# Router logits of token tile 0 ahead of the transposes of token tile 1, and in another PSUM bank

### Which function is being tuned?

```python
for i in range(DEPTH):                       # DEPTH = 2
    ...                                      # conv, SSD and attention mixers, x += ... @ w_out
    x = x + memory_cross_attention(...)
    h = rms_norm(x, ffn_norm_g[i])
    if i % 2 == 0:
        y = swiglu(h, ffn_w_gate[j], ffn_w_up[j], ffn_w_down[j])       # D_FF = 2816
    else:
        y = moe_swiglu(h, moe_w_router[j], moe_w_gate[j], moe_w_up[j], moe_w_down[j])
    x = x + y

def moe_swiglu(h, w_router, w_gate, w_up, w_down):
    logits = hf @ w_router                   # (256, 1024) @ (1024, 8)
    top_v, top_i = lax.top_k(logits, TOP_K)  # TOP_K = 2
    gates = softmax(top_v)
    ...                                      # sort by expert, run each block, add gates * y
```

### What was edited?

The logits go into a helper, `router_logits(tt)`, which does nothing in layer 0. Tile 0's transposes are followed by the wait for the PA banks' readers, the wait for the router's weights, tile 0's 16 logit matmuls, and then tile 1's transposes; tile 1's 16 logit matmuls come after the wait for its copies. The order of the waits and transposes changes in both layers. The logits land in PA[3] instead of PV[2], and VectorE reads them there.

```diff
--- before.py
+++ after.py
@@ -763,11 +763,23 @@
             project(1)
             released[14] = released[15] = v_full, nv[0]
 
-            for tt in range(NT):
-                normed_transposes(2, tt)
+            def router_logits(tt):
+
+                if L % 2:
+                    for k in range(KT):
+                        last = pe.matmul(PA[3][:, tt * N_EXP:(tt + 1) * N_EXP], HT[:, k, tt * P:(tt + 1) * P],
+                                         wr[:, k, :], start=(k == 0), stop=(k == KT - 1))
+                    if tt == NT - 1:
+                        last.then_inc(*router_full.up())
+
+            normed_transposes(2, 0)
             a_taken()
+            pe.wait_ge(in_ffn, 32)
+            router_logits(0)
+            normed_transposes(2, 1)
 
             pe.wait_ge(*v_free(L, nv[0]))
+            router_logits(1)
             if L % 2 == 0:
                 pe_dense(pe, L)
             else:
@@ -832,13 +844,6 @@
 
         def pe_moe(pe, L):
             M = L // 2
-            pe.wait_ge(in_ffn, 32)
-
-            for tt in range(NT):
-                for k in range(KT):
-                    last = pe.matmul(PV[2][:, tt * N_EXP:(tt + 1) * N_EXP], HT[:, k, tt * P:(tt + 1) * P],
-                                     wr[:, k, :], start=(k == 0), stop=(k == KT - 1))
-            last.then_inc(*router_full.up())
 
             pe.wait_ge(*mask_ready(M, 1))
             for at, pairs in ((0, [(tri_s, 0)]), (8, [(tri_s, 1), (ones, 0)]), (16, [(ones, 0), (ones, 1)])):
@@ -1831,7 +1836,7 @@
 
 
             dve.wait_ge(*router_full(M, 1))
-            step(v.tensor_copy(rin[:, :, 0:N_EXP], PV[2][:, 0:NT * N_EXP].rearrange("p (t e) -> p t e", t=NT)))
+            step(v.tensor_copy(rin[:, :, 0:N_EXP], PA[3][:, 0:NT * N_EXP].rearrange("p (t e) -> p t e", t=NT)))
             for tt in range(NT):
                 note(v.max(m8[:, tt, :], rin[:, tt, 0:N_EXP]))
             noted()
```

### What did one profiled run look like?

How to read it: one execution, slowest core, us unless ns; L and a number is a source line. 1 busy time by engine, 2 the same in 40 slices (tenths; PEclk the granted TensorE clock), 3 DMA queues, 4 the chain that set the end, 5 groups by cost and what they waited for, 6 DMA issues and landing times.

```text
span 1469.3 us, 22914 instructions
## 1 busy us (share of the span) xinstructions
PE 1379.6 (94%) x8814; PEld 1179.1 (80%) x8814; DVE 1025.6 (70%) x1539; ACT 851.9 (58%) x1295; POOL 30.8 (2%) x68
## 2 busy tenths in 40 slices
PE   7998978999989989778999999999999999999996
PEld 5866657999978666568888889888888898888885
DVE  3975136445428862347888888888888888888886
ACT  3134155344331342426787777777777777777775
POOL 1000000000000000000000000000000000000000
PEclk9999989999999999969999999999999999999999
DMA  9542313544632523234998989989989899899893
GB/s 376 216 158 87 132 41 101 200 176 175 242 142 105 222 94 125 86 143 146 373 403 298 374 352 368 378 318 376 396 307 367 364 344 386 328 369 398 312 359 139
DMA packets 37421, 377.41 MB, mean 257 GB/s; under 512 B 4560, under 2 KB 4832, under 8 KB 7680
## 3 DMA queue, kind: packets, MB, share of 16 engines
q1 hardware_dynamic: 33696, 365.97, 64.1%
q0 software_dynamic: 2416, 8.54, 2.4%
q10 hardware_dynamic: 1264, 2.29, 0.5%
HBM read 371.53 MB, written 5.24 MB: 256 GB/s over the span
## 4 chain that ended last, share of the span: by engine, by line
PE 88%; ACT 7%; DVE 2%; issue 2%; DMA 1%; ACTq 0%; POOLq 0%; DVEq 0%; POOL 0%
PE PA L469 16%; PE PA L781 14%; PE PA L783 14%; PE PA L782 14%; PE PA L808 6%; PE PA L804 6%; PE PA L805 6%; PE PV L469 4%; ACT FB_R L1083 2%; ACT HT L1083 1%; PE PV L899 1%; PE PV L805 1%; PE PV L808 1%; PE PV L804 1%; PE PA L531 1%
## 5 line engine op out<-in xcount | busy, mean ns | idle before, releaser
L1485 DVE TENSOR_TENSOR W_R<-W,FB_R 128x2048 fp32r<-128x2048 f32 (+1 forms) x399 | 699.6, 1755 | 128.6 <-ACT FB_R L1083 128.0
L1083 ACT ACTIVATE FB_R<-W 128x2048 fp32r<-128x2048 f32 (+1 forms) x399 | 591.1, 1481 | 7.4 <-PE PV L808 7.4
L781 PE MATMUL PA<-FB_R,HT_R 128*96 128x256 f32 x1408 | 405.2, 288 | 2.9 <-DVE HT_R L1485 2.9
L783 PE MATMUL PA<-FB_R,HT_R 128*96 128x256 f32 x1408 | 395.3, 281 | 0.0
L782 PE MATMUL PA<-W_R,HT_R 128*96 128x256 f32 x1408 | 394.8, 280 | 0.0
L781 PEld LDWEIGHTS PA<-FB_R,HT_R 128*96 128x96 f32 x1408 | 228.7, 162 | 13.6 <-issue 3.0
L782 PEld LDWEIGHTS PA<-W_R,HT_R 128*96 128x96 f32 x1408 | 228.6, 162 | 10.6
L783 PEld LDWEIGHTS PA<-FB_R,HT_R 128*96 128x96 f32 x1408 | 228.1, 162 | 0.0
L804 PE MATMUL PA<-FB_R,U_R 128*96 128x512 f32 (+1 forms) x396 | 156.5, 395 | 8.1 <-ACT U_R L1083 8.1
L805 PE MATMUL PA<-W_R,U_R 128*96 128x512 f32 (+1 forms) x396 | 155.1, 392 | 0.0
L469 PE MATMUL PA<-W,HT 128*128 128x384 f32 (+3 forms) x576 | 146.1, 412 | 6.6 <-ACT HT L1083 5.2
(11 more groups left out here) (306 smaller groups left out, 1417.4 us busy)
## 6 DMA issues: line engine op xcount, KB each, us to landing
W<-wffn_dram SPq DMA_DIRECT2D x200, 1536.0 KB, 8.8
W<-wmix_dram SPq DMA_DIRECT2D x32, 1536.0 KB, 8.1
H<-mem_dram ACTq DMA_DIRECT2D x2, 1024.0 KB, 6.1
X<-x_dram SPq DMA_DIRECT2D x2, 512.0 KB, 4.4
normed_rows<-H POOLq DMA_DIRECT2D x1, 1024.0 KB, 10.4
out_dram<-X POOLq DMA_DIRECT2D x1, 1024.0 KB, 12.1
H<-normed_rows,next_tok POOLq DMA_INDIRECT x8, 11.4
out_dram<-Z,this_tok POOLq DMA_INDIRECT x8, 8.5
```

Source lines behind the costliest of these rows:

```text
L781: pe.matmul(dst, a_high, b_high, start=start, stop=False, skip_group_check=True)
L783: return pe.matmul(dst, a_low, b_high, start=False, stop=stop, skip_group_check=True)
L1083: return act.activation(dst, src, ACT.Copy, scale=scale)
L1485: return v.tensor_tensor(dst, whole, high, ALU.subtract)
```

### How long did it take before?

| what | value |
|---|---|
| time, median of 3 (lowest, highest) | 1471.74 us (1470.10, 1472.77) |
| profiled execution: its time, its span | 1471.14 us, 1469.3 us |
| TensorE matmuls busy | 1379.6 us (94%) |
| VectorE busy | 1025.6 us (70%) |
| ScalarE busy | 851.9 us (58%) |
| chain that ended last, by engine | PE 88%, ACT 7%, DVE 2%, issue 2%, DMA 1% |
| mean granted TensorE clock | 0.976 of full speed |

### Faster or slower?

Change in run time: +0.26%.

| what | before | after |
|---|---|---|
| time, median (lowest to highest) | 1472.73 us (1470.10 to 1475.94), 20 runs | 1476.51 us (1473.13 to 1479.94), 20 runs |
| ratio of the times, 95% interval | 1 | 1.0026 (1.0017 to 1.0034) |
| profiled execution: its time, its span | 1471.14, 1469.3 us | 1475.15, 1472.7 us |
| mean granted TensorE clock | 0.976 | 0.978 |

The account below looks back on a forecast made before the run. TensorE runs gapless in the dense and expert loops, so delaying their first product delays the end. Layer 0's 1.3 to 2.0 us plus layer 1's 2.0 make about 3.5, giving 1475.2 us, between 1473.0 and 1477.2.

Parts of the forecast that it names:

- Layer 0 pays without any logits: Ahead of layer 0's dense loop: tile 1's transposes wait for ScalarE's copies, start 1.3 us later; up to 2.0 added.
- The term for slow transposes: In layer 0, if the clock has fallen, eight transposes take 1.97 instead of 1.09 us, making the delay up to 2.0.
- Layer 1, 2.0 us: Ahead of layer 1's routing: copies, half the logits, transposes, VectorE's copy, other half in sequence; logits end 2.0 us later.
- everything behind, that it shifts whole: After layer 1's logits: the rest of the routing and the expert loop shift whole by the 2.0 us added there.
- No logits could start much before VectorE had finished tile 1: In layer 1 the early logits win nothing, since VectorE finished tile 1 at 643.98 and copies end at 643.22.
- The bank: Logits in a separate bank: claimed to remove no wait that the profile shows.
- The way out at full clock: Layer 1's logits and transposes at full clock: some 3 us off, gain about 1, kernel ends at about 1472.

### Why was the prediction right?

The change made the kernel 0.26% slower (ratio 1.0026, 1.0017 to 1.0034; 1472.73 to 1476.51 us). The forecast was slower, 3.5 us more, at 1475.2 us with a range of 1473.0 to 1477.2.

The kernel before measured 1 us higher over 20 runs than over the 3 runs that the forecast started from (1472.73 and 1471.74), so the difference, 3.5 against 3.8, is what the forecast is to be judged by.

**Main cause.** Tile 1's transposes used to start as soon as its rows were normalised. Now they wait, in both layers, until ScalarE has copied tile 0 out of PSUM, and ScalarE does that only behind the squares of tile 1. With the transposes alone moved back in front, and the other bank and the early logits kept, the kernel took 1472.7 us, ratio 0.9994 (0.9985 to 1.0004) to the kernel before: the whole loss is gone.

**Layer 0 pays without any logits: right.** The forecast gave 1.3 us for the wait, up to 2.0 with slow transposes. The stretch from the squares of tile 1 to the first dense product grew from 6.13 to 7.79 us, by 1.66, with transposes of 1.64 instead of 1.09 us. With this wait alone added to the kernel before, it grew by 1.98, with transposes of 1.97, and the kernel took 1476.0 us against 1471.8 (ratio 1.0018, 1.0008 to 1.0029). Of the 1.66, the dense loop gave back 0.55 in the profiled execution of the kernel after (190.06 us before, 189.51 after), where the clock rose 3.2 us after the loop's first product and not 4.5 (granted clock 0.68 in 236 to 238 us, against 0.57 in 232 to 234 before); of the 1.98 it gave back nothing (190.17). The term for slow transposes was not worked out: 1.3 and 1.97 - 1.09 make 2.2, and the forecast said 2.0. The rows bear out 2.0, since from the transposes' start to the end of VectorE's copies it took 1.98 us with fast transposes and 2.70 with slow ones, 0.72 more and not 0.88: with fast transposes VectorE's two copies, 1.29 together, were what took the time.

**Layer 1, 2.0 us: right.** The stretch from VectorE's small copy, which releases the squares of tile 1, to its read of the logits grew from 11.82 to 13.79 us, by 1.97. The forecast's terms against the rows: half of the logits 3.5 and 3.58 us, transposes at the low clock 1.97 and 1.95. With the wait kept but no logits between, the stretch was 12.64 us: of the 1.97, the wait is 0.82 and the logits in the way are 1.15. What the forecast said of everything behind, that it shifts whole, held too: from the read of the logits to the end of the span it was 818.2 us before and 818.3 after.

**TensorE's program order.** The rows of tile 1 were ready at 643.28, ScalarE's copies ended at 644.56, and the transposes came at 648.04, after the 16 logit products. The Trainium skill, in "TensorE: Matmul & The Clock Gate", section "Part 2: What happens when you issue a matmul", says that only weight loads may be pulled ahead and that matmuls stay in program order. The trace agrees: the transposes' first weight load began at 647.83, while the logits, by their row, ran to 644.61 + 3.58 = 648.19, and the first transpose began at 648.04, behind the start of the last logit product.

**"No logits could start much before VectorE had finished tile 1": right in size.** The room was 0.76 us (643.22 to 643.98 in the kernel before). Where the logits started at the end of ScalarE's copies and the transposes stayed in front, the stretch became 0.81 us shorter (11.01 against 11.82), too little for the whole time to show.

**The bank: right.** It neither won nor cost: the kernel with the transposes back in front reads its logits from the new bank, and took 1472.7 us.

**The way out at full clock: right not to count on, right in kind.** The clock was at 0.50 by 644 us, where the logits began, as in the kernel before. Where ScalarE copied tile 0 ahead of tile 1's squares in layer 1, the first 16 products ran at the full clock and took 1.95 instead of 3.58 us, and they ran in time that was otherwise idle; the stretch fell to 10.57 us, 1.25 below the kernel before and 0.44 below the one with the transposes back in front, and the kernel took 1473.9 us (ratio 1.0001, 0.9990 to 1.0012) with layer 0 still paying its share. So the idea behind the change works in layer 1 once the copies aren't late, with the clock high as it was there: at the low clock the first 16 products would have pushed the transposes back by 1.2 us, an estimate from 644.99 + 3.58 against 647.37. The forecast's size for this way out was too small: it gave some 3 us, while the rows make it 2 x (3.58 - 1.95) for the logits and 0.7 for the transposes, 4.0, so that layer 1 would have gained 2 and not 1 (an estimate).

**The size of the whole.** 1.66 to 1.98 in layer 0 and 1.97 in layer 1 make 3.6 to 3.95 us, less the 0.55 that the dense loop gave back in one trace and not in two others; 0.26% of 1472.73 is 3.8, with an interval of 2.5 to 5.0. The forecast of 3.5 took layer 0 near the low end of its range. Runs of one kernel spread over 6 to 7 us, so the time by itself doesn't tell 3.5 from 3.95. With layer 0 put back and layer 1 as changed, the ratio was 1.0011 (0.9998 to 1.0023), 1.6 us, which alone can't be told from zero; layer 1's share rests on its stretch, 13.79 and 13.80 against 11.82 us, and on the unchanged 818 us behind it.

### What carries over to other kernels?

Work moved forward in an engine's program carries its wait with it, and everything behind it waits too, in every layer that runs the same code. Before moving it, ask when its input is ready in the trace (here ScalarE's copies, 1.3 us after tile 1's rows) and what stands behind it that could already have run. Here either the transposes stay in front, or the producer's order is changed as well, so that the input is early.

### What did the runs show of the hardware?

**The moment at which the clock rises moves the time by over a microsecond.** In the profile's windows TensorE's granted clock is 0.50 or 1.00, or a mean of the two where it changed inside, and when it rises differs from run to run. The gather of tokens in layer 1, the same 32 matmuls, took 5.56 us in the kernel before and 6.79 with the wait but no logits between. The windows (stretch, its us, busy us of TensorE's matmuls and weight loads, VectorE, ScalarE and GpSimd with counts, granted clock, DMA share, GB/s) of 660 to 662 us are, in the kernel before:

```profile
660.00:662.00 2.00, 2.00 (x18) 2.00 (x17) 0.88 (x13) 1.03 (x4) 0.00 (x0) 0.90 0.00 0
```

and in the kernel with the wait but no logits between, with the window behind it:

```profile
660.00:662.00 2.00, 2.00 (x12) 2.00 (x11) 1.35 (x26) 0.83 (x4) 0.00 (x0) 0.50 0.00 0
662.00:664.00 2.00, 2.00 (x12) 2.00 (x12) 0.22 (x2) 0.21 (x1) 0.00 (x0) 0.58 0.00 0
```

With a mean of 0.90 the clock rose 0.4 us into the first, about 3.7 us after the gather's start at 656.70; in the other, whose gather started at 657.40, at about 663.7, 6.3 us after. The Trainium skill, in "TensorE: Matmul & The Clock Gate", section "Part 1: The HAM clock gate (the "warmup" mystery)", says that the point at which the clock rises varies from run to run. The traces agree that it varies. The same section of the Trainium skill puts the variation at 500 ns either way; the two rises here lie 2.6 us apart, counted from the gather's start, and the measurement decides. The 1.2 us that it made here in the gather, in code that no experiment touched, is more than half of either layer's share, so such a change is read from its own stretch and from many runs, not from one total. Another such place lies behind the dense loop, where 64 products of 256 columns, in code that no experiment touched, started at the low clock in the kernel before and at the full clock in the kernel after:

```profile
428.18 15.79 PE L469 MATMUL PA<-HT,W 128*128 128x256 f32 x64 [0.83 <-issue]
432.48 14.05 PE L469 MATMUL PA<-HT,W 128*128 128x256 f32 x64 [0.83 <-issue]
```

The granted clock was 0.50 at 428 to 430 us and 0.57 at 430 to 432 in the first, and 1.00 from 432 us on in the second. These 1.74 us are more than half of the 3 by which this part of the kernel differs between the two executions.

**The logits ran at the low clock throughout.** From 645 to 655 us the kernel before kept the granted clock at 0.50. In the first half TensorE's matmuls, the logits' products of 8 columns, filled all 5.00 us; 16 of them took 3.58 us there and 1.95 at the full clock.
